# Plain chunks begin on half of their low parts, and the adding transfer of low parts becomes two

### Which function is being tuned?

```python
def swiglu_ffn(h, w_in, w_out):          # w_in 1024 x 5632, w_out 2816 x 1024
    gu = h @ w_in
    g, u = jnp.split(gu, 2, axis=-1)
    return (jax.nn.silu(g) * u) @ w_out

x = x + 0.5 * swiglu_ffn(rms_norm(x, ffn1_norm[l]), ffn1_w_in[l], ffn1_w_out[l])
...   # mixer
x = x + 0.5 * swiglu_ffn(rms_norm(x, ffn2_norm[l]), ffn2_w_in[l], ffn2_w_out[l])
```

### Which lines change?

The wait on the adding transfer is split in two semaphores: `a11_landed` for the first block (512 columns, 256 KB), which op 1 reads, and `rest_landed` for the other two blocks (1024 columns, 512 KB), which ops 4 and 6 read. GpSimd issues two transfers for each "W" chunk in place of one. A plain chunk (all but the first of each feed-forward, which was already so in part) begins its gate tiles when the first half of its low parts is made, and waits for the second half after four of its eight steps.

```diff
 def consumed(c):                         # SyncE, before the next load into the slot
-    sp.wait_ge(low_landed[c % 2], 16 * (w // 2 + 1))
+    sp.wait_ge(a11_landed[c % 2], 16 * (w // 2 + 1))
+    sp.wait_ge(rest_landed[c % 2], 16 * (w // 2 + 1))

 def a_lows(c):                           # GpSimd
-    pool.dma_start(w_lo[:, at:at + A_COLS].bitcast(F32), raw[:, at:at + A_COLS],
-                   accum_op=ALU.add).then_inc(low_landed[c % 2], 16)
+    pool.dma_start(w_lo[:, at:at + BLOCK].bitcast(F32), raw[:, at:at + BLOCK],
+                   accum_op=ALU.add).then_inc(a11_landed[c % 2], 16)
+    pool.dma_start(w_lo[:, at + BLOCK:at + A_COLS].bitcast(F32), raw[:, at + BLOCK:at + A_COLS],
+                   accum_op=ALU.add).then_inc(rest_landed[c % 2], 16)

 def plain(f, c, meanwhile=None):         # TensorE
+    pe.wait_ge(low_made, lows_through(c) - 1)
+    in_tile(f, c, 0, range(KT // 2))
     pe.wait_ge(low_made, lows_through(c))
+    in_tile(f, c, 0, range(KT // 2, KT - 2))
     if meanwhile:
-        in_tile(f, c, 0, range(KT - 2))
         meanwhile()
-        in_tile(f, c, 0, range(KT - 2, KT))
-    else:
-        in_tile(f, c, 0)
+    in_tile(f, c, 0, range(KT - 2, KT))

 def seven_products(f, c, i=None):        # TensorE
     if op == 1:
         pe.wait_ge(high_made, count(i, 4, 2 * c + 2))
-        pe.wait_ge(low_landed[s], count(i, 16, 16 * (w // 2 + 1)))
+        pe.wait_ge(a11_landed[s], count(i, 16, 16 * (w // 2 + 1)))
+    if op == 4:
+        pe.wait_ge(rest_landed[s], count(i, 16, 16 * (w // 2 + 1)))
```

More of the change, by code:

```diff
@@ L262, in build @@
         minus_made = sem("minus_made")
-        low_landed = [sem("low_landed0"), sem("low_landed1")]
+        a11_landed = [sem("a11_landed0"), sem("a11_landed1")]
+        rest_landed = [sem("rest_landed0"), sem("rest_landed1")]
         s13_made, s2_made, s4_made = sem("s13_made"), sem("s2_made"), sem("s4_made")
```

### Where does the old version spend its time?

How to read it: one execution, slowest core, us unless ns; L and a number is a source line. 1 busy time by engine, 2 the same in 40 slices (tenths; PEclk the granted TensorE clock), 3 DMA queues, 4 the chain that set the end, 5 groups by cost and what they waited for, 6 DMA issues and landing times.

```text
span 905.9 us, 14481 instructions
## 1 busy us (share of the span) xinstructions
PE 891.5 (98%) x5450; PEld 789.4 (87%) x5450; DVE 665.7 (73%) x1195; ACT 472.4 (52%) x802; POOL 34.0 (4%) x61
## 2 busy tenths in 40 slices
PE   8999999999999999999998999999999999999998
PEld 7899988999999888777886778889988899999886
DVE  6998764788886667765878877698853688888442
ACT  7667531576664424456646655475721566664220
POOL 0001000010000000000000000000000000100000
PEclk9999999999999999999998999999999999999999
DMA  7366533767664234221221021266623666675330
GB/s 253 120 158 173 127 113 104 197 176 186 171 195 134 87 116 152 104 73 67 93 94 47 1 94 47 93 162 167 172 87 98 185 177 185 186 180 153 108 127 35
DMA packets 21500, 117.69 MB, mean 130 GB/s; under 512 B 2640, under 2 KB 2768, under 8 KB 14160
## 3 DMA queue, kind: packets, MB, share of 16 engines
q1 hardware_dynamic: 16128, 88.32, 27.8%
q0 software_dynamic: 5328, 28.84, 16.0%
HBM read 86.74 MB, written 2.10 MB: 98 GB/s over the span
## 4 chain that ended last, share of the span: by engine, by line
PE 89%; DVE 4%; ACT 3%; DMA 2%; issue 2%; SPq 0%; DVEq 0%; ACTq 0%
PE bank L1421 29%; PE bank L1423 28%; PE bank L1422 28%; DMA w_lo<-raw 1%; PE bank L1641 1%; PE bank L1664 1%; PE bank L1603 1%; DVE ws_lo L931 1%; DMA x<-xT_dram 1%; ACT w_hi L537 1%; ACT w_lo L531 0%; PE bank L1654 0%; DVE t_lo L870 0%; PE bank L1577 0%; DVE sums L919 0%
## 5 line engine op out<-in xcount | busy, mean ns | idle before, releaser
L1421 PE MATMUL bank<-t_hi,w_hi 128*128 128x256 f32 (+1 forms) x848 | 253.7, 299 | 2.4 <-DMA w_lo<-raw 1.6
L1423 PE MATMUL bank<-t_hi,w_lo 128*128 128x256 f32 (+1 forms) x848 | 251.4, 297 | 0.0
L1422 PE MATMUL bank<-t_lo,w_hi 128*128 128x256 f32 (+1 forms) x848 | 251.2, 296 | 0.0
L1421 PEld LDWEIGHTS bank<-t_hi,w_hi 128*128 128x128 f32 x848 | 159.5, 188 | 9.3 <-DMA w_lo<-raw 1.7
L511 ACT ACTIVATE w_hi<-raw 128x1024 fp32r<-128x1024 f32 (+2 forms) x106 | 89.0, 888 | 149.9 <-PE bank L1423 149.9
L1422 PEld LDWEIGHTS bank<-t_lo,w_hi 128*128 128x128 f32 x848 | 159.2, 188 | 6.0 <-issue 0.5
L1423 PEld LDWEIGHTS bank<-t_hi,w_lo 128*128 128x128 f32 x848 | 159.4, 188 | 5.2
L1421 PE MATMUL bank<-act_hi,w_hi 128*128 128x512 f32 x352 | 137.1, 390 | 0.0
L1423 PE MATMUL bank<-act_hi,w_lo 128*128 128x512 f32 x352 | 137.1, 389 | 0.0
L1422 PE MATMUL bank<-act_lo,w_hi 128*128 128x512 f32 x352 | 137.0, 389 | 0.0
L858 DVE TENSOR_TENSOR w_lo<-raw,w_hi 128x1024 fp32r<-128x1024 f32 (+2 forms) x106 | 103.5, 1018 | 10.9 <-ACT w_hi L511 10.4
(11 more groups left out here) (216 smaller groups left out, 1550.5 us busy)
## 6 DMA issues: line engine op xcount, KB each, us to landing
raw<-w_in_dram SPq DMA_DIRECT2D x43, 1024.0 KB, 4.8
w_lo<-raw POOLq DMA_DIRECT2D x36, 768.0 KB, 5.7
raw<-w_out1b_dram SPq DMA_DIRECT2D x8, 768.0 KB, 4.5
raw<-w_qkv_dram SPq DMA_DIRECT2D x6, 1024.0 KB, 4.8
raw<-w_out2b_dram SPq DMA_DIRECT2D x8, 768.0 KB, 4.4
raw<-w_out1a_dram SPq DMA_DIRECT2D x8, 640.0 KB, 3.8
raw<-w_out2a_dram SPq DMA_DIRECT2D x8, 640.0 KB, 3.8
raw<-w_rnn_dram SPq DMA_DIRECT2D x4, 1024.0 KB, 4.8
```

The costliest lines, as they stand in the source:

```text
L1421: pe.matmul(dst, s_hi, m_hi, start=first, stop=False, skip_group_check=added)
L1422: pe.matmul(dst, s_hi, m_lo, start=False, stop=False, skip_group_check=added)
L1423: return pe.matmul(dst, s_lo, m_hi, start=False, stop=last, skip_group_check=added)
```

### What were the times without the change?

| what | value |
|---|---|
| median of 3 runs | 906.05 us (905.86 to 907.32) |
| the profiled execution's own time | 907.83 us |
| its span | 905.9 us |
| mean granted TensorE clock | 0.996 of full speed |
| TensorE matmul busy | 891.5 us (98%) |
| VectorE busy | 665.7 us (73%) |
| ScalarE busy | 472.4 us (52%) |
| GpSimd busy | 34.0 us (4%) |
| L858, low parts of one half of a plain chunk, mean of one | 1018 ns |
| L473, issue of an adding transfer, x36, mean of one | 864 ns |
| L473, 768 KB, median from issue to landing | 5.7 us |
| `raw<-w_in_dram`, 1024 KB, median from issue to landing | 4.8 us |

### What did the forecast say?

TensorE was taken to bound the kernel, its matmuls busy for 891.5 of 905.9 us. Waits of 0.7 plus 1.6 us given back make 2.3 us, so 903.8 us, range 902.9 to 905.3.

### Did it help?

The edit hardly moved the run time (-0.22%).

The changed kernel takes 903.66 us (median of 22 runs, 903.14 to 905.88) against 905.86 us before (22 runs beside them, 904.30 to 907.41): a ratio of 0.9978, 95% interval 0.9971 to 0.9985. That is 2.0 us by the ratio, 2.2 us by the medians. 903.8 us was predicted.

A forecast was written before the change was run, and what follows sets the result against it.

The forecast's parts named there:

- both waits for the adding transfer: TensorE's two waits at op 1 of seven-product chunks: both would go, giving back 1.6 us in all.
- short waits cost more than their idle rows say: TensorE's short waits: they cost a little more than their idle rows, evening out the 0.2 us given back.
- the first block would land some 2 us earlier: Adding transfer for op 1: a third of the bytes on its own lands some 2 us earlier or more.
- the other blocks would do no harm at op 4: Second transfer: lands about 0.9 us later, but op 4 stands 4.2 us behind op 1, so no new wait.
- the wait at the second plain chunk: TensorE's wait for low parts at 19.93 us: would go whole, giving back 0.7 us.
- meet the copies out of PSUM next: Second feed-forward: TensorE, ahead by 1.3 us, meets the copies out of PSUM; 0.2 us given back.
- the two small effects: TensorE: 0.2 us given back at copies out of PSUM, and short waits' extra cost; they even out.
- the bound of 0.2%: Whole kernel: 903.8 us lies just beyond it; chances 0.62 faster by more, 0.33 within, 0.05 slower.
- The way to a slower kernel that was feared: Second transfer and split descriptors delay loads or ScalarE and VectorE by 0.1 us in 36 chunks: 907.4 us; slower 0.05.

### Why the time came out as predicted, although one term did not

The main cause of the gain is that op 1 of a seven-product chunk starts on the first 256 KB of the low parts, which land 3.3 us after their issue, in place of 768 KB, which take 5.7 us. With the transfer and its waits divided and nothing else, the ratio was 0.9982 (0.9971 to 0.9992), the whole change 0.9978 (0.9971 to 0.9985); with two transfers but op 1 waiting for both, the kernel became slower than it was, 1.0017 (1.0008 to 1.0026).

- That both waits for the adding transfer would go, 1.6 us in all: right. Counted from the matmul ahead of each wait to the second one behind it, the changed kernel gained 0.56 us where op 1 stood until 85.42 us before, and 1.54 us where it stood until 644.28 us, 2.1 us together. That short waits cost more than their idle rows say was right too, at 0.5 us for the two: the gap between two matmuls at 84.83 and 85.42 us, 0.59 us, held a row of 0.32 us idle beside a normal spacing of 0.12, and the next matmul came 0.20 us later in place of 0.12.
- That the first block would land some 2 us earlier: 2.4 us (5.7 against 3.3). That the other blocks would do no harm at op 4, three products later: no wait for them is left in the changed kernel. Their transfer is issued 0.54 us behind the first, not 0.9 us as was estimated, and lands 5.5 us after its own issue.
- That the wait at the second plain chunk, 0.7 us, would go whole and count in full: **this step failed**. The wait went, and the chunk began 0.82 us earlier; but six steps into its gate tile the sum of squares is issued, which waits for VectorE's last addition, and that ended at 23.74 us whatever TensorE did. The matmul behind the sum came 0.25 us earlier (24.36 against 24.61). With only the plain chunks changed the kernel took 905.54 us, 0.999 of before (0.9981 to 0.9999), with a wait of 0.6 us at the sum. With the sum issued two steps later in the changed kernel, the wait went and the matmuls behind were 1.0 us earlier, 0.8 us of it counted from when the chunk's low parts were begun; that kernel took 903.29 us, 0.9967 (0.9954 to 0.998). The rows to see it in were those of VectorE in the kernel before: five additions from 19.79 us, 3.92 us long, ended at 23.71 us, and the sum was issued at 24.16. The plain part had 0.45 us to gain at most, not 0.7.
- That TensorE, once ahead, would meet the copies out of PSUM next and give back 0.2 us: right in kind, but it was 0.5 us. In the changed kernel op 4 stands a little in some chunks, 10.06 us apart, right behind ScalarE's copy. These are TensorE's timeline and, below it, ScalarE's:

```profile
88.58 0.28 PE L1427 MATMUL bank<-t_hi,ws_lo 128*128 128x256 f32 x1
88.77 0.38 PE L1425 MATMUL bank<-t_hi,w_hi 128*128 128x256 f32 x1
...
98.65 0.28 PE L1427 MATMUL bank<-t_hi,ws_lo 128*128 128x256 f32 x1
98.83 0.39 PE L1425 MATMUL bank<-t_hi,w_hi 128*128 128x256 f32 x1
```

```profile
88.34 0.37 ACT L558 ACTIVATE q_part<-bank 128x256 f32<-128x256 f32 x1
...
98.41 0.37 ACT L558 ACTIVATE q_part<-bank 128x256 f32<-128x256 f32 x1
```

The copy ends at 88.71 us, and op 4 starts at 88.77, 0.19 us behind the matmul ahead of it in place of 0.12, and the next one again 0.22 us later: 0.17 us for each such chunk. The lead of the changed kernel fell by 0.17 us at each of these two places and by 0.17 us behind the wait at 644 us.

So the total, 2.3 us predicted and 2.0 to 2.2 measured, came out nearer than its terms, and that is partly luck. The plain chunk gave 0.25 us in place of 0.7. The two waits gave 2.1 us and the copies took back 0.5: that the two small effects would even out was right, though each was more than the 0.2 us that was put down for them. Together this is 1.85 us. The remaining 0.15 to 0.35 us has no place in the traces that can be told from their scatter (0.3 us of the second wait's gain comes from closely spaced matmuls of the kernel before, from 637 to 642 us, which only lengthened that wait). The interval of the ratio, 1.4 to 2.6 us, holds either sum, and reaches to both sides of the bound of 0.2% (1.8 us), so that the gain is above this bound is likely and not shown. The way to a slower kernel that was feared, the later second transfer holding back the copies and additions or the loads, did not show: the kernel became faster, and the loads of `raw` took 4.8 us in both traces.

### What carries over to other kernels?

A transfer that feeds an early and a late reader can be divided so that the early reader waits for its own bytes; it pays only where that reader's wait is on the path, and the early reader's wait has to be divided too: with two transfers and a wait for both, this kernel lost 1.5 us (a ratio of 1.0017). When a wait goes, look for the next thing the engine will wait for before counting its time: list what the following instructions wait on and when that was made in the trace of before, since work that hangs on another engine does not move. Between two profiles of nearly the same time, compare the starts matmul by matmul: a step of the lead in a stage that was not touched (here 1.9 us at a lower clock) is not the change's.

### What did the runs show of the hardware?

The spacing of the 256-column matmuls is not one number. From 54 to 61 us, in the first seven-product chunk, these are TensorE's windows (length, busy time and count, granted clock, DMA share, GB/s), the kernel before first:

```profile
54.00:61.00 7.00, 7.00 (x62) 1.00 0.63 192
```

```profile
54.00:61.00 7.00, 7.00 (x65) 1.00 0.66 188
```

By their start times 59 matmuls started there before and 62 after (the windows also count those that were under way), 0.118 and 0.113 us apart, without a wait and at the full granted clock in both. Stretches at the closer spacing, half a chunk to three chunks long, stand at other places too: in the changed kernel from 277 to 285 us, in the kernel before from 602 to 609 and from 637 to 642 us, and with only the plain chunks changed from 738 to 769 us, where that execution won 1.2 us on the one before (0.9 us of it was gone again by 795 us). What sets the spacing was not tried and stays open. It is worth up to 0.4 us a chunk, so single profiles of these kernels say nothing on differences below that, except at a place where a wait ends.
